# One half of a shared expert moved from ahead of the routed experts to between two four-expert steps

## The chip, the cores and the metric

The kernel runs on one core of a Trainium2 chip. TensorE (PE in the profile) multiplies, VectorE (DVE) and ScalarE (ACT) empty PSUM and do the elementwise work, GpSimd (POOL) does a few additions and powers, and the queue of SyncE (SP) issues nearly all DMA transfers; 16 DMA engines carry them. The metric is the device time of one execution in microseconds.

## What is computed

One encoder layer over 256 tokens of width 1024 in float32: a mixer of four branches with a layer norm, then a mixture of experts with a layer norm. The change lies in the mixture:

```python
scores = sigmoid(xt @ w_router)                       # 64 experts, group-limited top 8
hid = silu(einsum('nd,edh->neh', xb, w_e_gate)) * einsum('nd,edh->neh', xb, w_e_up)
routed = einsum('neh,ehd->nd', hid * cb[..., None], w_e_down)
shared = (silu(xt @ w_s_gate) * (xt @ w_s_up)) @ w_s_down
return routed + shared
```

Each expert has gate and up matrices of 1024 x 256 and a down matrix of 256 x 1024, so 3.15 MB in float32; the shared expert has the same shapes. All 64 experts have to be read once.

## The kernel before

**Layout.** The tokens are two tiles of 128 (`NT` = 2). After the mixer, `h1T` holds the normalised stream with channels on partitions and `h1s` holds it split into a high and a low part. The router gives a mask of chosen experts. Six groups of matmuls count, with triangular and all-ones matrices, each token's rank within its expert (L838 to L844); VectorE makes `number` of them (L1696), which is the rank plus one where the expert is chosen and zero elsewhere. The experts are then put in an order of their number of tokens: `number` and the combine weights are transposed (L849), multiplied by a permutation (L857 to L859, `placed`), and VectorE and ScalarE make `place`, `wc` (weights, high and low part) and `order` (read by SP) from it. The experts 0 to 3 are fixed at the first four places, so their weights are loaded before the order is known.

**Steps.** 28 steps follow (`STEPS`): 22 with a pair of experts and 64 slots each, 2 wide ones (96 and 32 slots), 4 quads with four experts of 32 slots. A step on PE is: gate and up in two halves h of the contraction (L891, into bank 4), a gather for a later step (L870: `h1s` times a selection matrix `sel` into `xg`), the scatter of the step before (L904: adds `ys` to the output in banks 0 to 3), the transpose of its own selection and sum of weights (L942, L883), the transpose of `hid` (L948), the second gather, and the down (L964, into banks 6 and 7). ScalarE does the silu, one of two gathered banks and the high part of the output; VectorE the product, the other bank and the low part. A group of two steps needs four gathers; the first group's stand ahead of step 0.

**Loads.** There are two sets k = 0, 1 of weight buffers, each for two experts, in parts `gu[k][x][h]` and `dn[k][x]`. A pair step uses one set, a quad both. SP is one queue in program order: for each step it waits until `gu_used[h]` tells that PE is done with half h of that set, issues the loads of that half, and so on, and last waits for `dn_used` and issues the downs. A gate or up half of one expert is 0.52 MB, a down 1.05 MB.

**Shared expert before.** Its weights `ws_gu`, `ws_dn` come in during the mixer's end. Gate and up of token tile 0 run while VectorE picks the experts (L832), those of tile 1 right behind the rank matmuls (L845). The hidden state of both is transposed (L852, a helper at L811), and the down (L863, helper L819) is the first write to the output banks, behind `placed` and `place_read`, which VectorE signals when it has read the last of the placed numbers. Then the four first gathers run (L979), then step 0.

**Order on the other engines.** ScalarE goes through silu for both tiles, the copy of `by_expert`, the copies of `hidT`, the high weights, then the fills of the first gathers (L1235). VectorE makes `number` and then the permutation (L1698 to L1703), multiplies the hidden state, derives `place` and the compare for the first group (`compare_group(0, 0)`, L1733), the low weights, `place_read`, the compare of group 1, then its fills (L1747). The steps 1 to 16 are a loop of four times four on PE and VectorE, steps 17 to 27 are unrolled.

Of the kernel before, what the change touches and what calls it, by code (L numbers as in the profile page):

```python
# [48 lines left out]
LOOPED = (N_PAIR - 4) // 4  # L49
G_BANK, X_BANK, Y_BANK = 4, 5, 6  # L50
FIRST_BANKS = (5, 4, 6, 7)
# [34 lines left out]
def constants():  # L86
# [46 lines left out]
    slot = np.concatenate([np.tile(np.concatenate([np.arange(96.0), rank, cap, weight, order]), (P, 1)), *own, col], 1)  # L133
# [41 lines left out]
def build(nc, A, out):  # L175
# [107 lines left out]
    ys = m.at(r_c, "ys", [P, 2, D], F32R)  # L283
# [95 lines left out]
    def _(sp):  # L379
# [49 lines left out]
        def load_quad(q):  # L429

            who = [expert_at(first_place(q) + x) for x in range(4)]
            free = (q - 1, q) if q == N_PAIR + N_WIDE else (q, q)
            turn = (q % 2, 1 - q % 2)
            for h in range(2):
                for n, k in enumerate(turn):
                    sp.wait_ge(gu_used[h], free[n])
                    for x in range(2):
                        load_gate_up(who[2 * k + x], k, x, h)
            for n, k in enumerate(turn):
                sp.wait_ge(S["dn_used"], free[n])  # L440
                for x in range(2):
                    load_down(who[2 * k + x], k, x)
# [49 lines left out]
    def _(pe):  # L492
# [339 lines left out]
        dense_gate_up(0, ws_gu).then_inc(S["sh_gate_up"], 1)  # L832
# [12 lines left out]
        dense_gate_up(1, ws_gu).then_inc(S["sh_gate_up"], 1)  # L845
        pe.wait_ge(S["numbered"], 1)
        for a, src in enumerate((number, comb)):
            for t in range(NT):
                last = nc.tensor.transpose(ps[0:64, 1, (2 * a + t) * P:(2 * a + t + 1) * P], src[:, t], ident[:])  # L849
        last.then_inc(S["by_expert_turned"], 1)  # L850
        pe.wait_ge(S["scores_ready"], 1)
        dense_turn(S["sh_hid"], S["sh_turned"], 1)  # L852
        pe.wait_ge(S["perm_ready"], 1)
        pe.wait_ge(S["by_expert_ready"], 1)
        for a in range(2):
            for t in range(NT):
                mm(ps[:, 2 + a, t * 64:(t + 1) * 64], by_expert[0:64, a, t], perm[0:64], start=True, stop=True)  # L857
        mm(ps[0:1, 2, 256:320], expert_col, perm[0:64], start=True, stop=True)
        mm(ps[0:1, 2, 320:384], count_col, perm[0:64], start=True, stop=True).then_inc(S["placed"], 1)  # L859
        pe.wait_ge(S["ws_dn_landed"], 16)  # L860
        pe.wait_ge(S["place_read"], 1)
        pe.wait_ge(S["wc_hi"], 1)
        dense_down(ws_dn, S["sh_hidT"], 1, first=True).then_inc(S["sh_down"], 1)  # L863
# [32 lines left out]
        def groups(q):  # L896

            return q // 2

        def scatter(parity, half):  # L900

            for t in range(NT):
                for a in range(2):
                    last = mm(ps[:, 2 * t + half, :], selT[:, parity, t], ys[:, a, half * 512:(half + 1) * 512],  # L904
                              start=False, stop=a == 1, skip_group_check=True)
            return last

        def step(q, r, fills, kind=PAIR, after=PAIR, first=False):

# [18 lines left out]
            if more:  # L928
                if r % 2 == 0:
                    pe.wait_ge(S["sel_ready"], groups(q) + 2)  # L930
                pe.wait_ge(S["fill_dve"], q + 2)
                gather(nxt, 2 * (r % 2), X_BANK)
            if not first:
                for half in range(2):
                    pe.wait_ge(S["y_lo"], q * 2 + (half - 1))
                    pe.wait_ge(S["selT_ready"], q)
                    end = scatter((r + 1) % 2, half)
                end.then_inc(S["scattered"], 1)
            else:
                pe.wait_ge(S["cw_parts"], 1)  # L940
# [38 lines left out]
        for kk in range(4):  # L979
            gather(0, kk, FIRST_BANKS[kk])  # L980

        step(0, 0, fills_of(0), first=True)
        with pe.Fori(0, LOOPED) as i:
            for u in range(4):
                step(i * 4 + (1 + u), (1 + u) % 4, [((1 + u) % 2, i * 2 + (1 + (1 + u) // 2))])
        for q in range(1 + 4 * LOOPED, STEPS):
# [17 lines left out]
    def _(act):  # L1004
# [220 lines left out]
        dense_silu(S["sh_gate_up"], S["sh_silu"], 1)  # L1225
        act.wait_ge(S["by_expert_turned"], 1)
        nc.scalar.copy(by_expert[0:64].rearrange("p a t c -> p (a t c)"), ps[0:64, 1, :]).then_inc(S["by_expert_ready"], 1)
        dense_copy(S["sh_turned"], S["sh_hidT"], 1)
        act.wait_ge(S["placed"], 1)
        nc.scalar.copy(wc[:, :, :, 0], ps[:, 3, 0:128].rearrange("p (t e) -> p t e", t=NT)).then_inc(S["wc_hi"], 1)  # L1230
# [14 lines left out]
        def step(q, r, first=False):  # L1245
            if not first:
                outputs_high(q + (-1), first=isinstance(q, int) and q == 1)
            act.wait_ge(S["gu1_used"], q + 1)
# [6 lines left out]
        for kk in (0, 2):  # L1255
            fill_high(kk + 1, 0, kk, FIRST_BANKS[kk])
        step(0, 0, first=True)
        for q in range(1, 5):
            step(q, q % 4)
        with act.Fori(1, LOOPED) as i:  # L1260
            for u in range(4):
                step(i * 4 + (1 + u), (1 + u) % 4)
        for q in range(1 + 4 * LOOPED, STEPS):
            step(q, q % 4)
# [63 lines left out]
    def _(dve):  # L1328
# [354 lines left out]
        def dense_hidden(silu_done, done, count, weight):  # L1683
            for t in range(NT):
# [4 lines left out]
                else:  # L1689
# [3 lines left out]
        dve.wait_ge(S["ranks"], 1)  # L1693
        V.tensor_copy(count_col, ps[0:64, 0, 192:193])
        one(V.tensor_copy(rk, ps[:, 0, 0:192]))
        V.scalar_tensor_tensor(out=number[:], in0=rk[:, 0:128].rearrange("p (t e) -> p t e", t=NT), scalar=1.0, in1=chosen,  # L1696
                               op0=ALU.add, op1=ALU.mult).then_inc(S["numbered"], 1)
        one(V.tensor_tensor(key, rk[:, 128:192], weight_row, ALU.mult))  # L1698
        V.tensor_tensor(key, key, order_row, ALU.add)
        one(V.tensor_scalar(key_col, count_col, weight_col, order_col, ALU.mult, ALU.add))  # L1700
        one(V.tensor_scalar(ahead[0:64], key[0:64], key_col, None, ALU.is_gt))
        one(V.tensor_reduce(rank_col, ahead[0:64], AX.X, ALU.add))
        V.tensor_scalar(perm[0:64], rank_row[0:64], rank_col, None, ALU.is_equal).then_inc(S["perm_ready"], 1)  # L1703

        dense_hidden(S["sh_silu"], S["sh_hid"], 1, None)

        dve.wait_ge(S["placed"], 1)
        numbers = ps[:, 2, 0:128].rearrange("p (t e) -> p t e", t=NT)
        weights = ps[:, 3, 0:128].rearrange("p (t e) -> p t e", t=NT)
        V.tensor_copy(order[0:1], ps[0:1, 2, 256:320]).then_inc(S["order_ready"], 1)  # L1710
        V.tensor_tensor(key[0:1], ps[0:1, 2, 320:384], cap_row[0:1], ALU.subtract)
        one(V.tensor_scalar(place[:], numbers, -1.0, None, ALU.add))
        one(V.tensor_tensor(comb_over[:], numbers, cap_row.unsqueeze(1).to_broadcast([P, NT, N_EXPERTS]), ALU.is_gt))

        def compare_group(g, group):

            to = sel[:, group]
            if not isinstance(g, int) or kind_of(2 * g) == PAIR:
                n, w = 4, 64
                pl = place[:, :, 4 * g:4 * g + 4] if isinstance(g, int) else place[:, :, bass.ds(g * 4, 4)]  # L1720
# [14 lines left out]

        compare_group(0, 0)
        dve.wait_ge(S["wc_hi"], 1)
        one(V.tensor_tensor(comb_over[:], comb_over[:], weights, ALU.mult))
        V.tensor_tensor(wc[:, :, :, 1], weights, wc[:, :, :, 0].bitcast(F32), ALU.subtract).then_inc(S["wc_lo"], 1)
        dve.wait_ge(S["wc_lo"], 1)  # L1740
        V.tensor_reduce(tk[0:1, 990:991], key[0:1], AX.X, ALU.max).then_inc(S["place_read"], 1)
        compare_group(1, 1)
# [10 lines left out]
        dve.wait_ge(S["place_read"], 1)  # L1753
        V.tensor_scalar(over[0:1, 0:1], tk[0:1, 990:991], 0.5, None, ALU.is_gt).then_inc(S["over_ready"], 1)
# [15 lines left out]
        def step(q, r, group=None, after=PAIR, first=False):  # L1770
            if not first:
                outputs_low(q + (-1))
            else:
                slot_weights(0, 0, PAIR, S["weights_summed"], 1)
# [13 lines left out]
        step(0, 0, first=True)  # L1788
        with dve.Fori(0, LOOPED) as i:
            for u in range(4):  # L1790
                step(i * 4 + (1 + u), (1 + u) % 4, group=i * 2 + (2 + u // 2) if u % 2 == 0 else None)
        for q in range(1 + 4 * LOOPED, STEPS):
            step(q, q % 4, group=(q + 3) // 2 if q % 2 and q < STEPS - 3 else None, after=kind_of(min(q + 1, STEPS - 1)))
# [39 lines left out]
```

## Time and profile before

| | us |
|---|---|
| median of 3 runs (913.42 to 914.68) | 913.68 |
| the profiled execution | 915.64 |
| its span on the core | 913.7 |
| PE busy in the span | 825.1 (90%) |

A span is the time from the first to the last instruction of the core; times of the trace count from its start. Matmuls are pipelined and their ends are modelled. One line of the profile for a float32 matmul of the kernel can stand for more than one record, so "x16" counts records. The granted clock of PE is 1.00 at 2.4 GHz and 0.50 at 1.2 GHz.

### The profile page before, as it was taken

What the parts mean: (1) busy time and instruction counts of PE and PEld (TensorE: products, weight loads), DVE (VectorE), ACT (ScalarE), POOL (GpSimd) and SP (SyncE); (2) the same over time, 40 slices, a digit from 0 to 9 for tenths busy, and PEclk for the clock granted to TensorE, in tenths of its full rate; (3) what the DMA queues carried; (4) which work ended last, traced back from release to release, by engine and by line L of the source; (5) the groups of instructions that cost most, each with busy time, mean ns of one, the idle gap of its engine ahead of it and who ended that gap; (6) DMA issues with size and microseconds to landing.
All of it is one profiled execution on the core that took longest, in us unless ns stands there. A gap on an engine that the chain in (4) does not pass through costs nothing.

```text
span 913.7 us, 12541 instructions
## 1 busy us (share of the span) xinstructions
PE 825.1 (90%) x4918; PEld 533.9 (58%) x4918; DVE 342.3 (37%) x533; ACT 245.0 (27%) x363; POOL 72.9 (8%) x43
## 2 busy tenths in 40 slices
PE   2999998999998996899999999999999999957563
PEld 1999976999998975454545454545454532413221
DVE  5565756655663757412222222222122210201105
ACT  2345355864553322011111111111111100101000
POOL 1010003011451620000000000000000000000000
PEclk9999998999998996899999999999999999978876
DMA  9975443443341569529999999999999973999991
GB/s 324 279 238 167 150 142 119 141 137 102 131 140 51 180 223 415 218 76 413 411 413 413 414 412 414 414 414 412 415 410 414 412 301 113 416 414 410 415 390 50
DMA packets 75723, 263.22 MB, mean 288 GB/s; under 512 B 11168, under 2 KB 12064, under 8 KB 66720
## 3 DMA queue, kind: packets, MB, share of 16 engines
q1 hardware_dynamic: 69760, 256.53, 73.1%
q10 hardware_dynamic: 5920, 6.08, 2.3%
q8 instruction: 32, 0.52, 0.2%
q14 instruction: 11, 0.09, 0.0%
HBM read 260.48 MB, written 2.10 MB: 287 GB/s over the span
## 4 chain that ended last, share of the span: by engine, by line
PE 77%; DMA 7%; DVE 7%; SPq 4%; ACT 2%; issue 2%; POOL 1%; ACTq 0%; DVEq 0%; POOLq 0%
PE ps L891 22%; PE ps L524 13%; PE ps L964 11%; PE ps L870 6%; PE ps L904 5%; PE ps L514 4%; DMA gu<-in_w_e_up 3%; SPq L407 3%; PE ps L771 3%; DMA dn<-in_w_e_down 2%; PE ps L790 2%; PE ps L803 2%; PE ps L681 2%; DMA rawL<-in_w_in 1%; PE ps L819 1%
## 5 line engine op out<-in xcount | busy, mean ns | idle before, releaser
L891 PE MATMUL ps<-gu,xg 128*64 128x512 f32 (+1 forms) x1056 | 231.4, 655 | 32.9 <-DMA gu<-in_w_e_up 32.1
L891 PEld LDWEIGHTS ps<-gu,xg 128*64 128x64 f32 (+1 forms) x1056 | 67.3, 138 | 190.6 <-issue 190.6
L524 PE MATMUL ps<-aT,whi 128*128 128x256 f32 x800 | 151.9, 288 | 4.1 <-DVE aT L1361 4.1
L524 PEld LDWEIGHTS ps<-aT,whi 128*128 128x128 f32 x800 | 128.7, 195 | 5.8 <-DVE aT L1361 4.5
L1336 DVE TENSOR_TENSOR wlo<-rawL,whi 128x2048 fp32r<-128x2048 f32 x43 | 99.7, 2321 | 54.7 <-ACT whi L1029 54.6
L964 PE MATMUL ps<-dn,hidT 128*64 128x512 f32 (+1 forms) x528 | 112.7, 613 | 2.7 <-DMA dn<-in_w_e_down 2.7
L524 PE MATMUL ps<-aT,wlo 128*128 128x256 f32 x400 | 114.5, 286 | 0.0
L1777 DVE SCALAR_TENSOR_TENSOR hid<-ps,small,sil 128x256 f32<-128x256 f32 x28 | 13.6, 485 | 232.8 <-ACT sil L1249 232.8
L1029 ACT CAST whi<-rawL 128x2048 fp32r<-128x2048 f32 x43 | 81.8, 1907 | 40.0 <-DMA rawL<-in_w_in 17.4
L524 PEld LDWEIGHTS ps<-aT,wlo 128*128 128x128 f32 x400 | 78.2, 196 | 0.0
L1249 ACT ACTIVATE sil<-ps 128x256 f32<-128x256 f32 x28 | 10.7, 383 | 244.2 <-PE ps L891 244.2
L1767 DVE TENSOR_TENSOR ys<-ps,ys 128x512 fp32r<-128x512 f32 x56 | 38.8, 692 | 93.4 <-ACT ys L1243 93.4
L870 PEld LDWEIGHTS ps<-sel,h1s 128*128 128x128 f32 x448 | 57.1, 191 | 21.9 <-issue 21.7
L964 PEld LDWEIGHTS ps<-dn,hidT 128*64 128x64 f32 (+1 forms) x528 | 30.6, 130 | 63.8 <-issue 60.4
L870 PE MATMUL ps<-sel,h1s 128*128 128x256 f32 x448 | 67.3, 294 | 0.0
L1284 POOL TENSOR_TENSOR small<-small,pow_c 128x1 f32<-128x1 f32 (+1 forms) x9 | 11.3, 1251 | 656.0 <-DVE small L1348 584.1
L1243 ACT CAST ys<-ps 128x512 fp32r<-128x512 f32 x56 | 32.8, 586 | 112.1 <-PE ps L964 112.1
L904 PE MATMUL ps<-ys,selT 128*128 128x512 f32 x224 | 56.7, 394 | 0.3 <-DVE ys L1767 0.3
L514 PE MATMUL ps<-whi,aT 128*128 128x512 f32 (+1 forms) x160 | 48.2, 378 | 0.0
L904 PEld LDWEIGHTS ps<-ys,selT 128*128 128x128 f32 x224 | 40.1, 189 | 10.4 <-issue 2.5
L1780 DVE CAST selT<-ps 128x256 fp32r<-128x256 f32 x28 | 11.9, 425 | 61.9 <-PE ps L883 60.7
L514 PEld LDWEIGHTS ps<-whi,aT 128*128 128x128 f32 x160 | 29.6, 192 | 7.1 <-issue 2.0
(247 smaller groups left out, 828.7 us busy)
## 6 DMA issues: line engine op xcount, KB each, us to landing
gu<-in_w_e_gate SPq DMA_DIRECT2D x128, 512.0 KB, 10.2
gu<-in_w_e_up SPq DMA_DIRECT2D x128, 512.0 KB, 11.6
dn<-in_w_e_down SPq DMA_DIRECT2D x64, 1024.0 KB, 11.1
rawL<-in_w_in SPq DMA_DIRECT2D x36, 512.0 KB, 5.7
rawL<-in_w_gate SPq DMA_DIRECT2D x32, 512.0 KB, 4.4
rawL<-in_w_out SPq DMA_DIRECT2D x8, 512.0 KB, 4.2
rawL<-in_w_br_diff SPq DMA_DIRECT2D x4, 512.0 KB, 4.0
xin<-in_x SPq DMA_DIRECT2D x2, 512.0 KB, 6.6
```

The costliest lines, as they stand in the source:

```text
L407: sp.dma_start(gu[k][x][h][:, j].rearrange("p k c -> p (k c)"), src).then_inc(gu_landed[k][h], 16)
L514: last = mm(ps[:, bank, off:off + width], aT[:, a, 4 * half + k, t * P:(t + 1) * P], wv[w][:, k, c0:c0 + width], start=first, stop=half == ...
L524: last = mm(ps[:, bank, off:off + TOKENS], wv[w][:, k, c0:c0 + P], aT[:, a, 4 * half + k, :], start=first, stop=half == 1 and k == 3 and ( ...
L771: last = mm(ps[:, bank, (dt % 2) * TOKENS:(dt % 2 + 1) * TOKENS], wv[w][:, j, dt * P:(dt + 1) * P], yT[:, a, 2 * c + j, :], start=c != 4 a ...
L870: last = mm(ps[:, bank, k * 2 * P:(k + 1) * 2 * P], h1s[:, a, t, 2 * kk + k, :], sel[:, group, t], start=t == 0 and a == 0, stop=t == NT - ...
L891: last = mm(ps[c:c + w, G_BANK, :].rearrange("p (j c) -> p j c", j=2), xg[r // 2][:, 4 * h + k, (r % 2) * P + c:(r % 2) * P + c + w], gu[x ...
L904: last = mm(ps[:, 2 * t + half, :], selT[:, parity, t], ys[:, a, half * 512:(half + 1) * 512], start=False, stop=a == 1, skip_group_check= ...
L964: down = mm(ps[c:c + w, Y_BANK + half, :], hidT[:, 0, j, c:c + w], dn[x // 2][x % 2][:, j, half * 512:(half + 1) * 512], start=j == 0, sto ...
L1029: nc.scalar.copy(whi[:, n % 3], rawL[:, n % 3]).then_inc(S["hi_done"], 1)
L1243: nc.scalar.copy(ys[:, 0, half * 512:(half + 1) * 512], ps[:, Y_BANK + half, :]).then_inc(S["y_hi"], 1)
L1336: V.tensor_tensor(wlo[:, n % 3], rawL[:, n % 3], whi[:, n % 3].bitcast(F32), ALU.subtract).then_inc(S["lo_done"], 1)
L1767: V.tensor_tensor(ys[:, 1, half * 512:(half + 1) * 512], ps[:, Y_BANK + half, :], ys[:, 0, half * 512:(half + 1) * 512].bitcast(F32), ALU. ...
```

## The change

Of the shared expert, token tile 1 keeps its gate and up ahead of the ranks. The gate and up of tile 0 and the transposes and downs of both tiles move behind step 24, the first quad, on PE; on ScalarE and VectorE they stand in step 25 behind the reading of step 24's output. The down then adds to the output banks, and the scatter in step 1 becomes the first write to them. The first compare takes `number` in place of `place` (the row of slot numbers now begins at 1, and `place` keeps numbers plus one), directly behind `number`; the four first gathers stand behind it, with the turn by expert between the second and the third and the ordering behind the fourth. The gathers use banks 4, 6, 7, 5. Step 1 waits for `place_read`. `ys` moves to another place, as the shared weights stay in theirs. The loads of step 24 go out set by set (h 0, h 1, down of the free set, then the same of the other) in place of half by half over both sets. Steps 1 to 4 are unrolled and the loop runs three times four.

```diff
-LOOPED = (N_PAIR - 4) // 4
+PEELED = 5
+LOOPED = (N_PAIR - 8) // 4
+SHARED_AFTER = N_PAIR + N_WIDE
-FIRST_BANKS = (5, 4, 6, 7)
+FIRST_BANKS = (4, 6, 7, 5)
...
-    ys = m.at(r_c, "ys", [P, 2, D], F32R)
+    ys = m.at(r_in + 24 * KB, "ys", [P, 2, D], F32R)
...
+            if q == N_PAIR + N_WIDE:
+                for n, k in ((q - 1, q % 2), (q, 1 - q % 2)):
+                    for h in range(2):
+                        sp.wait_ge(gu_used[h], n)
+                        for x in range(2):
+                            load_gate_up(who[2 * k + x], k, x, h)
+                    sp.wait_ge(S["dn_used"], n)
                     for x in range(2):
-                        load_gate_up(who[2 * k + x], k, x, h)
+                        load_down(who[2 * k + x], k, x)
...
-        dense_gate_up(0, ws_gu).then_inc(S["sh_gate_up"], 1)
+        dense_gate_up(1, ws_gu).then_inc(S["sh_gate_up"], 1)
...
+        def shared_expert():
+
+            dense_gate_up(0, ws_gu).then_inc(S["sh_gate_up"], 1)
+            pe.wait_ge(S["y_lo"], 2 * SHARED_AFTER + 2)
             for t in range(NT):
+                pe.wait_ge(S["sh_hid"], 2 - t)
+                for j in range(2):
+                    last = nc.tensor.transpose(ps[:, 6 + t, j * P:(j + 1) * P], hid[:, t, j::2], ident[:])
+                last.then_inc(S["sh_turned"], 1)
+            pe.wait_ge(S["ws_dn_landed"], 16)
+            dense_down(ws_dn, S["sh_hidT"], 1, first=False).then_inc(S["sh_down"], 1)
...
             if not first:
+                if isinstance(q, int) and q == 1:
+                    pe.wait_ge(S["place_read"], 1)
...
-        for kk in range(4):
+        pe.wait_ge(S["scores_ready"], 1)
+        for kk in range(2):
             gather(0, kk, FIRST_BANKS[kk])
+        turn_by_expert()
+        pe.wait_ge(S["sh_hid"], 1)
+        for kk in range(2, 4):
+            gather(0, kk, FIRST_BANKS[kk])
+        put_in_order()
...
+            if q == SHARED_AFTER:
+                shared_expert()
...
+        fill_high(1, 0, 0, FIRST_BANKS[0])
+        by_expert_copy()
+        fill_high(3, 0, 2, FIRST_BANKS[2])
+        weights_high()
...
+        dve.wait_ge(S["sh_silu"], 1)
+        V.tensor_tensor(hid[:, 1], ps[:, 5, HID:2 * HID], sil[:, 1], ALU.mult).then_inc(S["sh_hid"], 1)
...
+        dve.wait_ge(S["numbered"], 1)
         compare_group(0, 0)
+        one(V.tensor_tensor(key, rk[:, 128:192], weight_row, ALU.mult))
```

## Rows read from the trace of the kernel before

**Rows 1.** The page, DMA rate in the span's 40 equal slices.

```profile
GB/s 324 279 238 167 150 142 119 141 137 102 131 140 51 180 223 415 218 76 413 411 413 413 414 412 414 414 414 412 415 410 414 412 301 113 416 414 410 415 390 50
```

**Rows 2.** Table of stretches: length, busy by engine (instructions), PE clock, DMA share, GB/s.

```profile
414.00:731.00 317.00, 317.00 (x1639) 158.26 (x1636) 74.33 (x159) 52.78 (x105) 0.00 (x0) 1.00 1.02 413
...
752.00:767.00 15.00, 15.00 (x47) 2.49 (x46) 1.54 (x3) 1.17 (x2) 0.00 (x0) 1.00 0.00 0
767.50:775.50 8.00, 8.00 (x26) 1.47 (x25) 0.00 (x0) 0.21 (x1) 0.00 (x0) 1.00 0.85 261
767.50:787.80 20.30, 20.30 (x86) 6.93 (x88) 3.12 (x7) 1.93 (x4) 0.00 (x0) 1.00 0.96 355
787.80:891.40 103.60, 68.78 (x442) 26.64 (x431) 10.56 (x23) 8.30 (x17) 0.00 (x0) 0.80 1.01 406
```

**Rows 3.** PE's waits from 700 to 914: us in total, times, longest.

```profile
PE ps L891 <- DMA gu<-in_w_e_up: 32.1, 6, 6.6
```

**Rows 4.** Timeline of the front, 373 to 404: start, duration, engine, line, records.

```profile
373.08 0.26 PE L844 MATMUL ps<-up_ones,tk 128*64 128x1 f32 x2
...
373.89 0.29 DVE L1696 SCALAR_TENSOR_TENSOR number<-tk 128x128 f32<-128x128 f32 x1
...
380.24 0.38 PE L849 MATMUL ps<-ident,number 128*64 128x128 f32 x2
...
380.67 0.40 PE L811 MATMUL ps<-ident,hid 128*128 128x128 f32 x2
...
381.77 1.10 PE L857 MATMUL ps<-tk,by_expert 64*128 64x64 f32 x8
381.88 0.37 ACT L1222 COPY hidT<-ps 128x256 f32<-128x256 f32 x1 [0.16 <-PE ps L811]
...
384.12 0.69 DVE L1733 TENSOR_TENSOR sel<-slot_no,place 128x512 fp32r<-128x512 f32 x1
...
385.68 9.46 PE L819 MATMUL ps<-ws_dn,hidT 128*128 128x512 f32 x16 [2.50 <-DVE tk L1741]
...
394.58 4.38 PE L870 MATMUL ps<-sel,h1s 128*128 128x256 f32 x32
...
396.13 0.59 ACT L1235 COPY xg<-ps 128x512 f32<-128x512 f32 x1 [12.64 <-PE ps L870]
...
399.00 0.69 DVE L1747 COPY xg<-ps 128x512 f32<-128x512 f32 x1 [1.22 <-PE ps L870]
...
399.80 3.65 PE L891 MATMUL ps<-gu,xg 128*64 128x512 f32 x16 [0.83 <-issue]
```

**Rows 5.** Table of stretches, for the granted clock (third number from the end).

```profile
384.00:390.00 6.00, 4.32 (x5) 1.85 (x6) 2.07 (x6) 0.00 (x0) 0.00 (x0) 0.50 0.01 3
...
803.00:806.00 3.00, 0.00 (x0) 0.00 (x0) 0.69 (x1) 0.56 (x1) 0.00 (x0) 1.00 1.02 406
...
278.00:281.00 3.00, 3.00 (x16) 3.00 (x15) 0.00 (x0) 0.00 (x0) 0.00 (x0) 0.50 0.03 10
```

**Rows 6.** Timeline of SP's queue: loads of step 24, first of each batch.

```profile
739.03 0.33 SPq L407 DMA_DIRECT2D gu<-in_w_e_gate  x1
...
767.48 0.33 SPq L407 DMA_DIRECT2D gu<-in_w_e_gate  x1
...
777.31 11.36 SPq L410 DMA_DIRECT2D dn<-in_w_e_down  x4
```

**Rows 7.** Timeline of PE in steps 24 and 25.

```profile
799.26 3.64 PE L964 MATMUL ps<-dn,hidT 128*32 128x512 f32 x32
...
808.75 6.07 PE L891 MATMUL ps<-gu,xg 128*32 128x512 f32 x32 [5.85 <-DMA gu<-in_w_e_up]
...
829.62 3.64 PE L964 MATMUL ps<-dn,hidT 128*32 128x512 f32 x32
```

**Rows 8.** Timeline of PE in the mixer, a gap and what follows it.

```profile
275.93 0.43 PE L714 MATMUL ps<-hv,accS 128*128 128x64 f32 x2 [1.82 <-POOL accS L370]
```

More of the change, by code:

```diff
@@ L132, in constants @@
     col[:64] = np.stack([e, weight, order], 1)
-    slot = np.concatenate([np.tile(np.concatenate([np.arange(96.0), rank, cap, weight, order]), (P, 1)), *own, col], 1)
+    slot = np.concatenate([np.tile(np.concatenate([np.arange(96.0) + 1.0, rank, cap, weight, order]), (P, 1)), *own, col], 1)
     out = {
@@ L431, in load_quad @@
             who = [expert_at(first_place(q) + x) for x in range(4)]
[L432 to L436, printed above, removed]
-                    for x in range(2):
-                        load_gate_up(who[2 * k + x], k, x, h)
[L439 to L442, printed above, removed]
+            if q == N_PAIR + N_WIDE:
[5 more added lines that the diff above has]
+                    sp.wait_ge(S["dn_used"], n)
+                    for x in range(2):
+                        load_down(who[2 * k + x], k, x)
+            else:
+                for h in range(2):
+                    sp.wait_ge(gu_used[h], q)
+                    for x in range(4):
+                        load_gate_up(who[x], x // 2, x % 2, h)
+                sp.wait_ge(S["dn_used"], q)
+                for x in range(4):
+                    load_down(who[x], x // 2, x % 2)
         def load_fixed(q):
@@ L853, in _ @@
[L853 to L861, printed above, removed]
@@ L862, in _, with turn_by_expert, put_in_order @@
-        pe.wait_ge(S["wc_hi"], 1)
-        dense_down(ws_dn, S["sh_hidT"], 1, first=True).then_inc(S["sh_down"], 1)
+        def turn_by_expert():
+            pe.wait_ge(S["numbered"], 1)
+            for a, src in enumerate((number, comb)):
+                for t in range(NT):
+                    last = nc.tensor.transpose(ps[0:64, 1, (2 * a + t) * P:(2 * a + t + 1) * P], src[:, t], ident[:])
+            last.then_inc(S["by_expert_turned"], 1)
+        def put_in_order():
+            pe.wait_ge(S["perm_ready"], 1)
+            pe.wait_ge(S["by_expert_ready"], 1)
+            for a in range(2):
+                for t in range(NT):
+                    mm(ps[:, 2 + a, t * 64:(t + 1) * 64], by_expert[0:64, a, t], perm[0:64], start=True, stop=True)
+            mm(ps[0:1, 2, 256:320], expert_col, perm[0:64], start=True, stop=True)
+            mm(ps[0:1, 2, 320:384], count_col, perm[0:64], start=True, stop=True).then_inc(S["placed"], 1)
@@ L894, in gate_up, with scatter @@
             last.then_inc(gu_used[h], 1)
-        def groups(q):
-            return q // 2
-        def scatter(parity, half):
+        def scatter(parity, half, first=False):
             for t in range(NT):
@@ L904, in scatter @@
                     last = mm(ps[:, 2 * t + half, :], selT[:, parity, t], ys[:, a, half * 512:(half + 1) * 512],
-                              start=False, stop=a == 1, skip_group_check=True)
+                              start=first and a == 0, stop=a == 1, skip_group_check=True)
             return last
         def step(q, r, fills, kind=PAIR, after=PAIR, first=False):
+            groups = fills[0][1] - 1
             more = not isinstance(q, int) or q < STEPS - 2
@@ L929, in step @@
                 if r % 2 == 0:
-                    pe.wait_ge(S["sel_ready"], groups(q) + 2)
+                    pe.wait_ge(S["sel_ready"], (q // 2 if isinstance(q, int) else groups) + 2)
                 pe.wait_ge(S["fill_dve"], q + 2)
@@ L936, in step @@
                     pe.wait_ge(S["selT_ready"], q)
-                    end = scatter((r + 1) % 2, half)
+                    end = scatter((r + 1) % 2, half, first=isinstance(q, int) and q == 1)
                 end.then_inc(S["scattered"], 1)
@@ L1691, in dense_hidden @@
                                            op1=ALU.mult).then_inc(done, 1)
[L1693 to L1713, printed above, removed]
+        dve.wait_ge(S["sh_silu"], 1)
+        V.tensor_tensor(hid[:, 1], ps[:, 5, HID:2 * HID], sil[:, 1], ALU.mult).then_inc(S["sh_hid"], 1)
         def compare_group(g, group):
@@ L1719, in compare_group @@
                 n, w = 4, 64
-                pl = place[:, :, 4 * g:4 * g + 4] if isinstance(g, int) else place[:, :, bass.ds(g * 4, 4)]
+                pl = (place if g else number)[:, :, 4 * g:4 * g + 4] if isinstance(g, int) else place[:, :, bass.ds(g * 4, 4)]
             elif kind_of(2 * g) == QUAD:
@@ L1742, in _ @@
-        compare_group(1, 1)
+        dve.wait_ge(S["ranks"], 1)
+        V.tensor_copy(count_col, ps[0:64, 0, 192:193])
+        one(V.tensor_copy(rk, ps[:, 0, 0:192]))
+        V.scalar_tensor_tensor(out=number[:], in0=rk[:, 0:128].rearrange("p (t e) -> p t e", t=NT), scalar=1.0, in1=chosen,
+                               op0=ALU.add, op1=ALU.mult).then_inc(S["numbered"], 1)
+        dve.wait_ge(S["numbered"], 1)
+        compare_group(0, 0)
+        one(V.tensor_tensor(key, rk[:, 128:192], weight_row, ALU.mult))
@@ new lines, in _, with weights_low @@
+        V.tensor_tensor(key, key, order_row, ALU.add)
+        one(V.tensor_scalar(key_col, count_col, weight_col, order_col, ALU.mult, ALU.add))
+        one(V.tensor_scalar(ahead[0:64], key[0:64], key_col, None, ALU.is_gt))
+        one(V.tensor_reduce(rank_col, ahead[0:64], AX.X, ALU.add))
+        V.tensor_scalar(perm[0:64], rank_row[0:64], rank_col, None, ALU.is_equal).then_inc(S["perm_ready"], 1)
+        def weights_low():
+            dve.wait_ge(S["placed"], 1)
+            numbers = ps[:, 2, 0:128].rearrange("p (t e) -> p t e", t=NT)
+            weights = ps[:, 3, 0:128].rearrange("p (t e) -> p t e", t=NT)
+            V.tensor_copy(order[0:1], ps[0:1, 2, 256:320]).then_inc(S["order_ready"], 1)
+            V.tensor_tensor(key[0:1], ps[0:1, 2, 320:384], cap_row[0:1], ALU.subtract)
+            V.tensor_copy(place[:], numbers)
+            V.tensor_tensor(comb_over[:], numbers, cap_row.unsqueeze(1).to_broadcast([P, NT, N_EXPERTS]), ALU.is_gt)
+            dve.wait_ge(S["wc_hi"], 1)
+            V.tensor_tensor(wc[:, :, :, 1], weights, wc[:, :, :, 0].bitcast(F32), ALU.subtract).then_inc(S["wc_lo"], 1)
+            dve.wait_ge(S["wc_lo"], 1)
+            one(V.tensor_reduce(tk[0:1, 990:991], key[0:1], AX.X, ALU.max))
+            V.tensor_scalar(over[0:1, 0:1], tk[0:1, 990:991], 0.5, None, ALU.is_gt).then_inc(S["over_ready"], 1)
+            V.tensor_tensor(comb_over[:], comb_over[:], weights, ALU.mult).then_inc(S["place_read"], 1)
+            dve.wait_ge(S["place_read"], 1)
@@ L1744, in fill_low, with shared_expert @@
+        def shared_expert():
+            dve.wait_ge(S["sh_silu"], 2)
+            V.tensor_tensor(hid[:, 0], ps[:, G_BANK, HID:2 * HID], sil[:, 0], ALU.mult).then_inc(S["sh_hid"], 1)
         def fill_low(count, group, kk, bank):
@@ L1750, in _ @@
             fill_low(kk + 1, 0, kk, FIRST_BANKS[kk])
-        dve.wait_ge(S["place_read"], 1)
-        V.tensor_scalar(over[0:1, 0:1], tk[0:1, 990:991], 0.5, None, ALU.is_gt).then_inc(S["over_ready"], 1)
+        weights_low()
+        compare_group(1, 1)
         def slot_weights(q, r, kind, summed, count):
@@ L1772, in step @@
                 outputs_low(q + (-1))
+                if isinstance(q, int) and q == SHARED_AFTER + 1:
+                    shared_expert()
             else:
@@ L1788, in _ @@
         step(0, 0, first=True)
+        for q in range(1, PEELED):
+            step(q, q % 4, group=(q + 3) // 2 if q % 2 else None)
         with dve.Fori(0, LOOPED) as i:
             for u in range(4):
-                step(i * 4 + (1 + u), (1 + u) % 4, group=i * 2 + (2 + u // 2) if u % 2 == 0 else None)
-        for q in range(1 + 4 * LOOPED, STEPS):
+                step(i * 4 + (PEELED + u), (PEELED + u) % 4, group=i * 2 + ((PEELED + 3) // 2 + u // 2) if u % 2 == 0 else None)
+        for q in range(PEELED + 4 * LOOPED, STEPS):
             step(q, q % 4, group=(q + 3) // 2 if q % 2 and q < STEPS - 3 else None, after=kind_of(min(q + 1, STEPS - 1)))
```

48 lines of the change are left out of this document (22 added, 26 removed).

## The prediction

> **What bounds the kernel now.** I read the page's 40 slices first, for the shape. The DMA rate stands near 413 GB/s from slice 19 on, behind a hole (76 GB/s in slice 18) and with another at slices 33 and 34 (301, 113) [rows 1]. So the expert part is near what the DMA engines carry, and twice they stand nearly still.
>
> Next the table of stretches, for who sets the pace between the holes [rows 2]. In 414 to 731 TensorE (PE) is busy 317.00 of 317 us and the DMA engines move 413 GB/s at full share. Both are full, so the order of waits must decide. The waits of PE from 731 on name only quad steps as waiting for weights: `gu` 32.1 us in six waits [rows 3], and between 414 and 731 there is no idle PE at all [rows 2]. Hence three regimes. Up to 731 PE sets the pace. In the two wide steps, 731 to 787.8, PE does too, and the DMA engines stand at 0 GB/s in 752 to 767 for want of free buffers [rows 2]. From 787.8 to 891.4 the DMA engines are full (406 GB/s) and PE waits for them [rows 2, 3].
>
> What follows from this: whatever is taken off PE ahead of step 0 moves the pair steps, the wide steps, and (since loads are issued when PE frees a buffer) the DMA-bound quads too. Work given to PE in the quads is free until a load is issued too late. The stretch ahead of step 0 is the one to read instruction by instruction [rows 4].
>
> **The front, part by part.** Before: the rank matmuls end on PE at 373.34. Then PE runs the second token half of the shared gate and up (to 380.24), turns `number` and `comb`, turns the shared hidden state, puts the experts in order (381.77 to 383.18), waits for `place_read`, runs the shared down (385.68, 9.46 us), and gathers (394.58). The last fill starts at 399.00, takes 0.69, and step 0 starts at 399.80 [rows 4]. From rank to step 0: 399.80 - 373.34 = 26.46 us.
>
> After, in the times of the old trace:
> - `number` is done on VectorE at 373.89 + 0.29 = 374.18. The compare for group 0 now follows at once; it takes 0.69 [rows 4]: done 374.9. The shared `hid` multiply that stands ahead of the ranks on VectorE has its silu input soon after PE's first gate-up, before the ranks end, so I cost it at nothing; if it were late it would cost about its own 0.4 us.
> - PE starts gathering at about 375.0, having stood for 1.65 us. One gather is 8 matmuls; fills 0 and 3 start 2.87 us apart, so 0.96 each [rows 4]. Gathers 0 and 1 end at 376.9.
> - The four turns by expert: 380.24 to 380.67 before, 0.43 [rows 4]. To 377.35. Gathers 2 and 3: to 379.25.
> - Putting in order: 381.77 to 383.18, 1.41 us [rows 4]. It needs the by-expert copy on ScalarE, which stands between two fills there and starts some 0.1 after the turn: 377.5 to 378.1, so ready. It ends at 380.7. The last fill, on VectorE from 379.35 to 380.05, is covered by it.
> - Step 0 starts at 380.75. From rank to step 0: 7.4 us.
>
> Gain at the front: 26.46 - 7.41 = **19.05 us**. Checked by what leaves: 6.9 of gate-up, 1.1 of hidden-state turns, 2.5 of wait for `place_read`, 8.9 from the down's start to the gather make 19.4; 1.65 of new wait comes in; 1.35 at the tail of gather and fill is now hidden: 19.1.
>
> Is something else late next? Step 0's second half needs `wc_lo`: the order is placed at 380.7, and the whole VectorE chain from there to `place_read` filled the 2.5 us from 383.18 to 385.68 before; PE's first half, 3.65 us, covers it [rows 4]. The compare of group 1 is behind it on VectorE, done by 384, and its gather starts after 388. `order_ready` comes at 381.0; SP issues step 2's weights only once step 0's first half frees the buffer, at 384.4, as before it did after step 0's first half. Steps 0 and 1 have their weights: the DMA engines were idle in 384 to 390 [rows 5], and step 1 starts only at 394.8. So the whole sequence moves rigidly by 19.05, loads included, and the pair and wide steps keep their lengths. Five peeled steps in place of one: the steps unrolled behind the loop (17 to 21) lie inside the same 317 us without idle PE [rows 2], so straight code costs nothing. The new wait for `place_read` in step 1 is met 20 us earlier. The extra constant and the moved `ys` cost nothing: no instruction is added, and `outb` is written after the last scatter.
>
> **The load order of the first quad.** Before, its first loads go out at 739.03, then SP stands until 767.48 for step 23's first half, with the other halves of the free pair queued behind, though their buffers are free (step 22 is done at 759.3); the last two down loads are held until 787.8 [rows 6]. From 767.5 to 787.8 the engines move 355 x 20.3 = 7.2 MB [rows 2] of 8.4 MB asked for (four groups of 2.1 MB: by the shapes in the code a gate or up half is 0.52 MB and a down 1.05 MB). So 1.2 MB, 2.8 us at 413 GB/s, is left over at 787.8. After, the free pair goes out whole by 759.3, into the hole, and nothing is left over at 787.8. But the queue is then empty, and a restart is slow: 261 GB/s over the first 8 us after 767.5 [rows 2], 1.2 MB short, 2.9 us. Net: **0 us**. Bounds: +2.8 gain if there is no slow start, 0.1 loss if it is as at 767.5. I take the slow start, since it is the same two-pair situation.
>
> **The shared half in the quads.** It goes onto PE behind step 24's down, which ends at 799.26 + 3.64 = 802.90 (old times) [rows 7]. Gate and up: 16 records of 128x512, 373.34 to 380.24 before, so 6.9. Then silu, multiply, turn and copy: before, 380.24 to the second copy's end 382.25, 2.0 [rows 4]. Down: the same 16 records, 6.9 at full clock (its 9.46 before is partly at the low one). Sum 15.8, to 818.7. Step 25 before started at 808.75, after a wait of 5.85 for weights; its second half at 819 again waited [rows 7]. Now the first half starts at 818.7 with its weights long there, and at the full clock takes 3.65, not 6.07: it frees its buffers at 822.35, not 814.8. Step 26's loads are issued then. Are the DMA engines still fed? At 787.8 there are 2.1 MB of step 24 and 12.6 MB of step 25 to go: 35.5 us at 413 GB/s plus 2.9 of slow start, until 826.2. The spare is 3.8 us (11.4 before). So the engines stay full, step 25's own down is over at about 834.4 (829.62 + 3.64 = 833.3 before [rows 7]), and step 26 waits for its weights anyway. Cost **0**; with the cover gone, 15.8 less the 5.85 of that wait, 9.95. The loads of step 25's down don't wait for the shared half, since step 24's down frees them at 802.9 in both.
>
> Sum: the profiled execution takes 915.64 (span 913.7); less 19.0 it is 896.6. The median of the runs, 913.68, lies 1.96 below that execution, so for the runs I forecast **894.7 us**.
>
> **The clock, row first.** At the front PE now stands for 1.65 us between small matmuls (64 columns and fewer) and the gather, then mixes gathers with turns and 64-column matmuls. The trace has such a mixture going badly: after a gap of 1.82 us PE ran small 64-column matmuls [rows 8], and the granted clock was 0.50 in 278 to 281, the 1.2 GHz level. After the old turns and the wait for `place_read` it was 0.50 in 384 to 390 too [rows 5]. Against it: 3 us of idle in 803 to 806 at 1.00 [rows 5], after dense work, and a gather is dense. A fall would cost about half of the 5 to 6 us at the lower level: 2.5. The Trainium skill, "TensorE: Matmul & The Clock Gate", Part 4: PE-mode transpose, says that transposes don't count as busy for the clock. By that rule the turn between the gathers would add to the light stretch and the sum would be 16.5; without it 19.0. The low clock behind the old turns agrees with that rule, without showing it alone.
>
> **Rivals.**
> - *Front clock falls* (above): gain 16.5, 897.2 us. For it, [rows 5, 8]; against it, two dense gathers of 1.9 us.
> - *The load order pays in full*: no slow start at 787.8, because two 1 MB transfers restart the queue and step 25's follow 3.6 us later. Gain 21.8, 891.9 us.
> - *A late load in the quads*: the bubble in the shared half lowers the clock (2 us of turns and waits), the block grows by 2 to 3 us and step 26's loads go out as the queue runs dry: 0 to 1 us of gap plus up to 2.9 of slow start. Gain 15 to 18, about 897.5.
> - *The shared half has no cover beyond step 25's wait*: 9.95 comes back, 904.6. Against it: the 32.1 us of waits in [rows 3].
> - *Slower*: the shared half runs wholly at 1.2 GHz, 2 x 13.8 + 2.0 = 29.6 us, and only the 5.85 covers it: 23.75 back against 19.05, 918.4. It decides once the block less 5.85 passes 19.05, so at a block of 24.9 us. Against it: PE comes out of a full-clock step 24 straight into 6.9 us of dense matmuls.
> - *The change does not do what it says*: the first gather stays behind something else (a bank, `hid`, ScalarE's order), and only the shared half's 15 us leave the front. Gain 16, near the first rival.
>
> **How the numbers follow.** Forecast, gain 18 to 20.3: 0.42. Front clock, or a gather held a little, 15.5 to 18: 0.27. Load order, 20.3 to 22: 0.11. Late load, 14 to 18: 0.13. No cover: 0.04. Slower: 0.03. The range 892.2 to 898.6 holds the forecast, nearly all of the front-clock case, most of the load-order case and about half of the late-load case: 0.8. The likeliest's own range is 893.4 to 895.7. A measurement of this kernel tells about 0.2%, 1.8 us, from no change. Faster 0.96, within 0.01, slower 0.03.
>
> **What would show it.** In the profile after: gathers start near 375 and step 0 near 380.8; granted clock of 372 to 392; PE without idle until the wide steps end, near 768.8; 0 GB/s gaps of several us between the first quad's groups and a low rate in the 8 us after step 24's start; the shared block on PE about 16 us behind step 24's down; no hole in the DMA rate some 38 us after step 24's start. The last down load should land 19 us earlier than before. I am wrong if step 0 starts past 384, if the DMA rate has a hole in the quads, or if the rate after step 24's start is full at once.

## The result and the profile after

The median went from 914.18 us (4 runs, 913.42 to 914.94) to 897.76 us (4 runs, 897.06 to 898.35): 16.4 us less, a ratio of 0.982 with a 95% interval of 0.9803 to 0.9837. The same kernel was measured twice more, in five rounds each: 894.65 against 913.79 (0.9782; 0.9764 to 0.98) and 895.4 against 913.49 (0.9793; 0.9776 to 0.981). The three gains are 16.4, 19.1 and 18.1 us; the forecast was 19.0, or 894.7 us for the runs, so the first result lies 3.1 above it. The profiled execution took 897.06 (span 894.6), 18.6 (19.1) below that of before.

The timeline of the changed kernel's front, columns as in [rows 4]:

```profile
374.20 0.26 PE L852 MATMUL ps<-up_ones,tk 128*64 128x1 f32 x2
...
375.27 0.69 DVE L1753 TENSOR_TENSOR sel<-slot_no,number 128x512 fp32r<-128x512 f32 x1
...
376.01 2.18 PE L887 MATMUL ps<-sel,h1s 128*128 128x256 f32 x16 [1.56 <-DVE sel L1753]
...
378.03 0.38 PE L858 MATMUL ps<-ident,number 128*64 128x128 f32 x2
...
378.39 2.16 PE L887 MATMUL ps<-sel,h1s 128*128 128x256 f32 x16
...
380.48 1.10 PE L866 MATMUL ps<-tk,by_expert 64*128 64x64 f32 x8
...
381.82 3.65 PE L908 MATMUL ps<-gu,xg 128*64 128x512 f32 x16
```

From the end of the rank matmuls (374.46) to step 0 (381.82) it is 7.36 us, against 26.46 in [rows 4]: 19.10 gone. The ranks themselves end 1.12 later than before, 0.92 of it from the mixer, whose code did not change, so step 0 starts 17.98 earlier.

The quads of the changed kernel on PE, to compare with [rows 7]:

```profile
769.27 7.45 PE L908 MATMUL ps<-gu,xg 128*32 128x512 f32 x62
...
781.30 3.64 PE L981 MATMUL ps<-dn,hidT 128*32 128x512 f32 x32
784.87 7.13 PE L811 MATMUL ps<-ws_gu,h1T 128*128 128x512 f32 x16
793.03 0.72 PE L877 MATMUL ps<-ident,hid 128*128 128x128 f32 x4 [1.03 <-DVE hid L1788]
794.06 7.10 PE L827 MATMUL ps<-ws_dn,hidT 128*128 128x512 f32 x16 [0.31 <-ACT hidT L1249]
801.09 7.07 PE L908 MATMUL ps<-gu,xg 128*32 128x512 f32 x64
...
819.56 6.45 PE L908 MATMUL ps<-gu,xg 128*32 128x512 f32 x32 [3.19 <-DMA gu<-in_w_e_up]
...
872.28 5.34 PE L981 MATMUL ps<-dn,hidT 128*32 128x512 f32 x32 [1.88 <-DMA dn<-in_w_e_down]
```

Step 24 starts at 769.27, 17.97 before its old 787.24: the 20 steps between have kept their length to 0.01 us. The shared half takes PE from 784.87 to 801.09, 16.2 us, step 25 then runs both halves without a wait, and step 26 waits for its weights again. The last down starts 19.09 earlier (891.37 before). That this meets the forecast of 19.0 is partly luck: the front gives 19.10, the late ranks take 1.12 away, and the time from step 24 to the last down happens to be 1.12 shorter in this trace (103.01 against 104.13). In the two other traces of the changed kernel it is 104.13 and 103.95, and the spans are 18.3 and 17.3 below that of before.

Two more rows of before, the second half of step 25 and the stretch behind the wait ahead of its first half, tell what the 16.2 us replaced:

```profile
818.99 6.07 PE L891 MATMUL ps<-gu,xg 128*32 128x512 f32 x32 [4.17 <-DMA gu<-in_w_e_up]
```

```profile
809.00:810.00 1.00, 1.00 (x8) 0.22 (x4) 0.00 (x0) 0.00 (x0) 0.00 (x0) 0.50 1.03 410
```

Before, step 25 waited 5.85 and 4.17 us for weights, and behind each wait PE ran for a while at a granted clock of 0.50, so that its two halves took 6.07 each. Now both together take 7.07. That is 10.0 us of waits and 5.1 us of low clock, 15.1 in all; gate and up of step 25 end only 1.1 us later against step 24 than before.

PE's waits in the changed kernel, from step 0 on, show the same: of 32.1 us in six waits for gate and up [rows 3], four with 19.6 are left; the waits for downs were 2.7 before too (0.92 and 1.82).

```profile
PE ps L908 <- DMA gu<-in_w_e_up: 19.6, 4, 6.6
PE ps L981 <- DMA dn<-in_w_e_down: 2.7, 2, 1.9
```

### The profile page after: what moved, and what is told of

It is laid out like the page before. It is cut to its first block, busy times and chain, and to the rows that moved or that the text cites. A ratio compares the mean times of both kernels' runs of the same rounds, so it can differ in the third digit from the quotient of the medians.

```text
span 894.6 us, 12495 instructions
## 1 busy us (share of the span) xinstructions
PE 819.2 (92%) x4918; PEld 532.1 (59%) x4918; DVE 342.2 (38%) x533; ACT 245.3 (27%) x363; POOL 72.9 (8%) x43
## 4 chain that ended last, share of the span: by engine, by line
PE 79%; DVE 7%; DMA 6%; SPq 3%; ACT 2%; issue 2%; POOL 2%; ACTq 0%; DVEq 0%; POOLq 0%
PE ps L908 22%; PE ps L532 13%; PE ps L981 12%; PE ps L887 6%; PE ps L917 5%; PE ps L522 4%; PE ps L779 3%; DMA dn<-in_w_e_down 2%; PE ps L798 2%; SPq L409 2%; PE ps L811 2%; DMA gu<-in_w_e_up 2%; PE ps L689 2%; DMA rawL<-in_w_in 1%; DVE wlo L1375 1%
## 5 line engine op out<-in xcount | busy, mean ns | idle before, releaser
L908 PE MATMUL ps<-gu,xg 128*64 128x512 f32 (+1 forms) x1056 | 226.6, 636 | 19.6 <-DMA gu<-in_w_e_up 19.6
L1056 ACT CAST whi<-rawL 128x2048 fp32r<-128x2048 f32 x43 | 81.8, 1908 | 39.2 <-DMA rawL<-in_w_in 16.4
```

Source lines behind the costliest of these rows:

```text
L908: last = mm(ps[c:c + w, G_BANK, :].rearrange("p (j c) -> p j c", j=2), xg[r // 2][:, 4 * h + k, (r % 2) * P + c:(r % 2) * P + c + w], gu[x ...
L1056: nc.scalar.copy(whi[:, n % 3], rawL[:, n % 3]).then_inc(S["hi_done"], 1)
```

## The experiments

Twelve runs were made, two of them of the changed kernel again. "Front" is the time from the end of the last rank matmul to step 0. The timeline shows the gate and up of step 24 as a short and a long entry; "quads" is the time from the start of the long one (787.24 before) to the start of the last down.

**1. The changed kernel again**, twice.

> The changed kernel itself. The two profiled spans are 19.1 us apart, the medians 16.4. If the difference is the draw of the executions, this gives a gain between 16 and 19 us with the front from the end of the rank matmuls to step 0 again at 7.4 us. If the clock falls at the front in some executions (the rival), the front takes 9 to 10 us in the trace and the gain stays near 16.5 us.

> The changed kernel once more. The traces so far put the end of the mixer's last product between 343.5 and 345.8 us, in identical code, so single executions scatter by some 2.5 us ahead of the change. Then this gives a gain between 16 and 20 us again, and a front of 7.4 us. If the two earlier gains (16.4 and 19.1) were two states of the changed part itself, the front or the quads differ in length from the traces seen.

Measured: the medians above; both fronts are 7.36 us and the granted clock of 372 to 394 is 1.00 in each, as in this stretch of the first trace:

```profile
372.00:394.00 22.00, 20.44 (x129) 13.05 (x129) 8.76 (x29) 3.76 (x8) 0.00 (x0) 1.00 0.61 215
```

The mixer's last product, in code that is the same in all kernels, starts at 344.35 in the trace of before and between 343.46 and 345.93 in those of the other kernels. The last down took 5.1 to 5.3 us in some traces and 3.64 (full clock) in others. So executions scatter by some 2.5 us ahead of the change and by 1.7 at the end; the changed part is steady. The rival of a falling front clock is out, and the gain is known to about 16 to 19 us, not better.

**2. The shared half directly ahead of step 0**, the new order of the gathers kept.

```diff
         put_in_order()
+        shared_expert()
         step(0, 0, fills_of(0), first=True)
...
-            if q == SHARED_AFTER:
-                shared_expert()
```

ScalarE and VectorE do their part in the same place. The down is again the first write to the output banks, so it waits for `place_read`, and step 1's scatter adds.

> The changed kernel, but the moved half of the shared expert stands directly ahead of step 0, behind the new order of the gathers. If the gain of the front is 15.8 us of moved work and about 3 us of better order, the front takes 7.4 + 16 = 23.4 us (26.5 before) and the time is 3 us below before, 16 above the changed kernel. Rival: the gain is nearly all in the moving, and this is within 1 us of before.

Measured: 911.57 us, ratio 0.9977 (0.9965 to 0.9988), 2.0 below before (1.1 to 3.2 by the interval). The rows on PE:

```profile
381.40 7.13 PE L811 MATMUL ps<-ws_gu,h1T 128*128 128x512 f32 x16
390.52 7.11 PE L827 MATMUL ps<-ws_dn,hidT 128*128 128x512 f32 x16 [0.31 <-ACT hidT L1251]
397.56 3.65 PE L911 MATMUL ps<-gu,xg 128*64 128x512 f32 x16
```

The ranks end at 374.05 there, so the front is 23.51 us. Of the 19.10 us, 2.95 come from the better order and 16.15 from the half having gone. In the better order, PE's wait for `place_read` (2.50) is gone, the down takes 7.11 in place of 9.46, and the last fill is covered; against them stand the new wait of 1.56 and 2.0 us between gate-up and down. These shares were not measured one by one.

**3. The shared half behind step 19**, a pair step.

```diff
-SHARED_AFTER = N_PAIR + N_WIDE
+SHARED_AFTER = N_PAIR - 3
```

> The changed kernel with the moved half behind step 19, a pair step in which PE has no idle time. If the quads' waits are what hides it, all 16 us come back: 3 us below before. Rival: if the DMA engines set the pace of the pair steps too (they are full there), the half is hidden here as well and the time is that of the changed kernel.

Measured: 911.79 us, 0.9983 (0.9967 to 0.9998), 1.8 below before. All of the half is back: from step 0 (380.11) to step 24 (783.93) it is 403.82 us, against 387.45 in the changed kernel, 16.4 more. So a full DMA share does not make the DMA engines the bound: in the pair steps PE sets the pace, and only the quads' waits hide work.

**4. Without the late half.**

```diff
         def shared_expert():
-            dense_gate_up(0, ws_gu).then_inc(S["sh_gate_up"], 1)
             pe.wait_ge(S["y_lo"], 2 * SHARED_AFTER + 2)
...
-            dense_down(ws_dn, S["sh_hidT"], 1, first=False).then_inc(S["sh_down"], 1)
+            mm(ps[:, 7, 0:64], ident_r[:], ident_r[:, 0:64], start=True, stop=True).then_inc(S["sh_down"], 1)
```

> The changed kernel without the late half of the shared expert: its gate and up, silu, product, turns and down are left out, so the output lacks the shared expert. If the quads cover it, the time is that of the changed kernel, within 0.5 us, though 16 us of PE work are gone. If the loads of step 26 are late by it, this is 1 to 4 us faster; with no cover beyond the one wait, about 10 us.

Measured: 898.27 us, 0.9822 (0.9802 to 0.9841). It is not faster, though 16 us of PE work are gone. The quads take 103.46 us, against 103.01, 104.13 and 103.95 in the three traces of the changed kernel, and the front is the same. The expected 0.5 us was missed all the same: the median is 3.6 above that of the changed kernel in the same rounds (894.65), and the two intervals do not meet (0.9782; 0.9764 to 0.98), so it is not shown to be scatter. Some 0.9 of it lies outside the span (2.6 to 3.0 us in this kernel, 1.9 to 2.0 in the changed one). The two profiled spans are both 895.4, so the rest lies in executions without a trace, and its cause stays open. In the traces the half is hidden.

**5. The late gate and up twice.**

```diff
+            dense_gate_up(0, ws_gu)
             dense_gate_up(0, ws_gu).then_inc(S["sh_gate_up"], 1)
```

> The changed kernel with the late gate and up done twice, 6.9 us more of PE behind step 24. The forecast put the spare of the loads at 3.8 us, the new trace at 1.5 to 2: the DMA engines run dry for 3 to 5.5 us, with a slow start up to 2.9 more, so 3 to 8 us slower than the changed kernel. Rival: PE still waits 19.6 us for weights in the later quads, so 6.9 us more cost nothing.

Measured: 902.81 us, 0.9894 (0.9869 to 0.9919), 5.0 to 8.2 above the three medians of the changed kernel; the quads take 109.56 us, 5.4 to 6.6 more than in the three traces of the changed kernel. The hole is plain in the table of stretches (columns as in [rows 2]), and SP's first load of step 26 stands in its timeline:

```profile
806.00:808.00 2.00, 2.00 (x12) 0.63 (x14) 0.00 (x0) 0.00 (x0) 0.00 (x0) 1.00 0.56 229
808.00:810.00 2.00, 2.00 (x24) 0.56 (x20) 0.00 (x0) 0.00 (x0) 0.00 (x0) 1.00 0.02 8
810.00:812.00 2.00, 2.00 (x24) 0.65 (x20) 0.00 (x0) 0.00 (x0) 0.00 (x0) 1.00 0.00 0
812.00:814.00 2.00, 2.00 (x24) 0.52 (x16) 0.00 (x0) 0.00 (x0) 0.00 (x0) 1.00 0.78 270
```

```profile
811.30 0.34 SPq L409 DMA_DIRECT2D gu<-in_w_e_gate  x1
```

By the rates at 413 GB/s, the engines ran dry at 807.1, that is 38.3 us after step 24's long entry (768.77). The bytes of 812 to 814 are those of 1.3 us at that rate, as if the load issued at 811.30 had begun at 812.7, 1.4 later. In the changed kernel that load goes out at 804.94, 35.7 us after the entry (769.27), and the rate has no hole there:

```profile
804.94 0.34 SPq L409 DMA_DIRECT2D gu<-in_w_e_gate  x1
```

```profile
806.00:808.00 2.00, 2.00 (x23) 0.39 (x12) 0.00 (x0) 0.00 (x0) 0.00 (x0) 1.00 0.96 393
808.00:810.00 2.00, 2.00 (x16) 1.78 (x13) 0.48 (x1) 0.97 (x2) 0.00 (x0) 1.00 1.02 406
```

So its spare is 38.3 - 35.7 = 2.6 us to the issue, and by this estimate some 1.2 once the delay behind the issue is taken off, not 3.8. The rival, that the 19.6 us of later waits would take up the 6.9, is out: those waits come after the loads they wait for have been issued late.

**6. The shared half behind step 25.**

```diff
-SHARED_AFTER = N_PAIR + N_WIDE
+SHARED_AFTER = N_PAIR + N_WIDE + 1
```

> The changed kernel with the moved half behind step 25, the second quad. The same wait for weights stands there, so the time is that of the changed kernel within 0.5 us; if the changed kernel's DMA engines lose something behind step 24, it is up to 1.5 us faster; if the queue is leaner behind step 25, 1 to 3 us slower.

Measured: 897.39 us, 0.9813 (0.9791 to 0.9834); quads 103.10 us. No difference that this measurement can tell.

**7. The load order, undone alone and done alone.** `load_quad` of the kernel before in the changed kernel, and the new one in the kernel before:

```diff
-            if q == N_PAIR + N_WIDE:
-                for n, k in ((q - 1, q % 2), (q, 1 - q % 2)):
-                    for h in range(2):
-                        sp.wait_ge(gu_used[h], n)
...
+            for h in range(2):
+                for n, k in enumerate(turn):
+                    sp.wait_ge(gu_used[h], free[n])
```

> The changed kernel with the old load order of the first quad. By the forecast (an empty queue starts slowly) the load order is worth 0 and this runs as long as the changed kernel, within 0.5 us. By the rival (no slow start) it is 1.5 to 2.8 us slower. The old order leaves 1.2 MB over at the start of step 24.

> The kernel before with the new load order of the first quad alone. Forecast: 0 against before, within 0.5 us. Rival: 1.5 to 2.8 us faster than before.

Measured: 896.53 us, 0.9801 (0.9781 to 0.9822), with the old order; 914.16 us, 1.0003 (0.9992 to 1.0014), with the new order alone. The second settles it: its interval reaches about 1 us either way, and the rival's gain of 1.5 to 2.8 us lies outside. The first alone would not: it is 1.9 us above the changed kernel of the same rounds (894.65), with intervals that overlap. In the first 8 us of step 24 the old order moves 421 GB/s (first fence, from the run with the old order) and the new one 297 (second fence, changed kernel) and 302 (third, new order alone):

```profile
769.57:777.57 8.00, 8.00 (x73) 2.66 (x66) 0.71 (x2) 0.97 (x2) 0.00 (x0) 1.00 1.01 421
```

```profile
769.27:777.27 8.00, 8.00 (x73) 2.66 (x66) 0.70 (x2) 0.97 (x2) 0.00 (x0) 1.00 0.76 297
```

```profile
787.88:795.88 8.00, 8.00 (x73) 2.66 (x66) 0.70 (x2) 0.97 (x2) 0.00 (x0) 1.00 0.78 302
```

What is loaded early (1.2 MB by the forecast) is nearly lost again by an empty queue: (421 - 297) x 8 us = 1.0 MB. The change of order is neutral here.

But the loss is not the low rate that the forecast took from the stretch behind 767.5. In the changed kernel the two downs that restart the queue go out at 769.90, 0.6 us after step 24's start, and the rate is full 2.1 us later. Before, four gate and up loads restarted it at 767.48, and in windows of 1 us the rate was 246 GB/s or less but for one (303) until 773. First the changed kernel, then before:

```profile
769.90 0.81 SPq L412 DMA_DIRECT2D dn<-in_w_e_down  x2
```

```profile
770.00:772.00 2.00, 2.00 (x24) 0.65 (x20) 0.69 (x1) 0.49 (x1) 0.00 (x0) 1.00 0.41 86
772.00:774.00 2.00, 2.00 (x26) 0.54 (x19) 0.00 (x0) 0.00 (x0) 0.00 (x0) 1.00 1.01 422
```

```profile
770.00:772.00 2.00, 2.00 (x7) 0.34 (x6) 0.00 (x0) 0.00 (x0) 0.00 (x0) 1.00 0.98 219
772.00:774.00 2.00, 2.00 (x7) 0.34 (x6) 0.00 (x0) 0.00 (x0) 0.00 (x0) 1.00 0.95 330
774.00:776.00 2.00, 2.00 (x12) 0.97 (x12) 0.22 (x1) 0.38 (x1) 0.00 (x0) 1.00 1.02 406
```

All of the 1.0 MB is lost by 772, while little moves. Why the gate and up loads restart more slowly than the downs was not tested.

**8. Wide steps in tiles of one width.** The trace behind the forecast showed DMA engines at 0 GB/s in the wide steps [rows 2]. The wide steps are 28.4 us long because a gate and up takes 15.9 us, though a quad streams more records in less than half of that. The first row is the changed kernel's step 22:

```profile
712.92 15.90 PE L908 MATMUL ps<-gu,xg 128*64 128x512 f32 x48
```

```diff
-         ((0, 64, 0), (64, 32, 0), (96, 32, 1)),
+         ((0, 32, 0), (32, 32, 0), (64, 32, 0), (96, 32, 1)),
```

> The changed kernel, the wide steps' tile of 64 columns and that of 32 of the same expert cut into three of 32, so that all four tiles are of one width. In the wide steps a gate and up takes 15.9 us for 48 records and a down 8, in the quads 7.2 and 3.6 for 64 and 32 records. If the mixed widths are what keeps the tiles from running at once, a wide step shrinks from 28.4 to about 15.4 us, step 24 starts 26 us earlier, and the DMA engines, which lose 20 us in the hole, become the bound: 16 to 20 us faster than the changed kernel. If not, the same or 2 us slower for more instructions.

> As wide_by_32, with the moved half behind step 25 in place of step 24. Where the DMA engines bind, PE waits more behind each quad and either place is covered: the time of wide_by_32 within 1 us. If PE reaches step 24 with the loads behind it, one place may save 1 to 3 us.

> As wide_by_32, with the old load order of the first quad. With the hole nearly gone, the loads held back behind step 23's first half are few: within 1 us of wide_by_32. If the new order matters most when PE is quick, 2 to 5 us slower.

Measured: 875.16 us, 0.9575 (0.9553 to 0.9597); with the half behind step 25 876.71, 0.9596 (0.958 to 0.9612); with the old load order 876.09, 0.959 (0.9572 to 0.9608). The three don't differ beyond their intervals. All are some 19 to 20 us below the changed kernel in the same rounds (895.4) and 37 to 38 below before. The same steps 22 and 24 in the first of them, and its DMA rate from step 22 on:

```profile
713.77 7.07 PE L908 MATMUL ps<-gu,xg 128*32 128x512 f32 x64
...
725.41 3.64 PE L981 MATMUL ps<-dn,hidT 128*32 128x512 f32 x32
728.87 7.05 PE L908 MATMUL ps<-gu,xg 128*32 128x512 f32 x64
...
749.66 9.45 PE L908 MATMUL ps<-gu,xg 128*32 128x512 f32 x64 [5.52 <-DMA gu<-in_w_e_up]
```

```profile
713.00:728.00 15.00, 15.00 (x122) 6.96 (x122) 3.05 (x7) 2.47 (x5) 0.00 (x0) 1.00 1.02 413
728.00:743.00 15.00, 15.00 (x130) 7.20 (x126) 3.81 (x8) 2.43 (x6) 0.00 (x0) 1.00 1.02 413
743.00:760.00 17.00, 11.48 (x84) 3.64 (x77) 1.72 (x3) 1.10 (x3) 0.00 (x0) 0.80 0.96 377
```

A wide step now takes 15.1 us (713.77 to 728.87). Of 26 us freed on PE some 20 reach the end: PE now waits 5.52 us for weights at the start of step 24, and the DMA engines are the bound from there. The edit changes the widths and also the number of tiles, from three to four, so this run does not tell which of the two matters. This is the fastest version found.

## Why the prediction was right or wrong, point by point

- *The three regimes* held. Experiment 3 shows it for the pair steps, 8 for the wide steps, and the unchanged length of the quads in 4 for the quads.
- *The front*, 7.41 us forecast, is 7.36 in the trace; every piece is within 0.2: the wait 1.55 (1.65 forecast, from the ranks at 374.46 to 376.01), two gathers and the turn 2.38 (2.35), two more gathers 2.09 (1.90), the ordering up to step 0 1.34 (1.50). The part that leaves, 19.05, is 19.10.
- *Everything moves rigidly, no other wait takes over*: step 0 to step 24 kept its length to 0.01 us. Straight code for steps 1 to 4 cost nothing.
- *The front clock rival* did not come about: 1.00 in all three traces of the changed kernel. The 1.55 us of standing and the turn between dense gathers did not lower it. The Trainium skill ("TensorE: Matmul & The Clock Gate", Part 4: PE-mode transpose) says that transposes don't count as busy for the clock in the same way. These traces neither confirm nor refute it: one turn of 0.4 us between gathers left the granted clock at 1.00.
- *The load order worth 0*: right in the sum, and right that an empty queue takes back what is loaded early. The slow start was wrong in kind, though: step 24's start was not the same situation as 767.5. Little moves until 772, 2.1 us behind the first issue, and then the rate is full, where the forecast had 261 GB/s over 8 us. The rival had it that two 1 MB transfers restart the queue, and they did; it was wrong in giving that no cost. The forecast loss (1.2 MB) and the measured one (1.0) are near each other though they come about differently, so that the net of 0 came out is in part luck.
- *The shared half*: 15.8 forecast, 16.2 measured (the two matmul blocks 7.0 each in place of 6.9, the waits between 2.2 in place of 2.0). Its cost of 0 was right, to within the 1.1 us by which the quads of the changed kernel differ from trace to trace.
- *The spare of 3.8 us was mis-sized*: 1.2 by experiment 5. Counted from step 24's long entry, the forecast has the engines dry after 39.0 us (826.2 - 787.24) and the next load issued after 35.1 (822.35 - 787.24). Measured were 38.3 and 35.7: 0.7 sooner and 0.6 later, which leaves 2.6 of 3.8. The other 1.4 us, from the issue to the bytes, the forecast left out. The forecast of no cost held with about 1.2 us to spare.
- *The forecast for the runs, 894.7*, against 897.76, 894.65 and 895.4. The likeliest range, 893.4 to 895.7, holds the second and third. The profiled span, 19.1 below that of before, agreed with the forecast by luck, as shown above; the two other traces give 18.3 and 17.3. The mis-sized step is the subtraction of 1.96 between execution and median, taken as fixed: for the changed kernel that difference is -0.7, 2.75 and 2.93 in the three measurements.

## What to carry to other kernels

Both engines full does not tell which one binds: moving the same 16 us block to three places (ahead of the loop, into the PE-paced steps, into the DMA-paced steps) does, and it costs about 16, 16 and 0 us. Before hiding work under another engine's stretch, work out when that engine's next order is due, first bytes included, not only whether it is busy. And the same idle stretch of the DMA engines that a cleverer order of loads could not turn into time was worth 20 us once the cause, two slow steps on PE, was taken away.

## What the runs showed of the hardware

- Three column tiles of 64, 32 and 32 columns take 15.9 us for the 48 records of a gate and up; four of 32 take 7.07 us for 64, in the same step with the same weights; two of 64 take 7.04 for 32. The downs: 8.0 against 3.64 us. Only this one mixture was run, so whether the widths or the number of tiles does it stays open.
- After their queue ran empty, the DMA engines reached full rate 2.1 us after the issue of two 1 MB downs (769.90 to 772), but only after 5.5 us where gate and up loads of 0.5 MB restarted it (767.48 to 773).
- PE standing for 1.56 us between small matmuls and gathers kept a granted clock of 1.00 in all three traces of the changed kernel; after the old turns and a wait of 2.50 us it was 0.50 [rows 5], and 0.50 too behind the quad's wait of 5.85 us.
